# A hybrid attention layer on eight cores: dense groups of eight matmuls as one piece each in the list schedule, in place of two halves

**Profile.** How to read it: one execution, slowest core, us unless ns; L and a number is a source line. 1 busy time by engine, 2 the same in 40 slices (tenths; PEclk the granted TensorE clock), 3 DMA queues, 4 the chain that set the end, 5 groups by cost and what they waited for, 6 DMA issues and landing times.

```text
span 4734.9 us, 83003 instructions; the slowest of 8 cores (4713.3 to 4734.9 us)
## 1 busy us (share of the span) xinstructions
PE 4243.1 (90%) x27576; PEld 2091.6 (44%) x27576; DVE 2128.2 (45%) x5189; ACT 1638.8 (35%) x2117; POOL 847.8 (18%) x976
## 2 busy tenths in 40 slices
PE   4688899899978889899987988999998888899999
PEld 1344454344434445444444444544444444444444
DVE  1546654142454665314255566533335555552324
ACT  1345573101134557210123556621103455642010
POOL 2232212110132222101023222200002322220001
PEclk7799899999989989999998999999998999999999
DMA  9553227942443322533352233343334323334221
GB/s 161 145 137 102 83 80 176 217 127 76 134 121 88 101 87 80 187 81 113 82 172 81 87 97 99 95 167 96 98 98 151 91 79 95 97 103 156 90 87 69
DMA packets 258813, 531.05 MB, mean 112 GB/s; under 512 B 38816, under 2 KB 86176, under 8 KB 255584
## 3 DMA queue, kind: packets, MB, share of 16 engines
q1 hardware_dynamic: 225648, 473.38, 31.9%
q0 software_dynamic: 32752, 52.35, 7.5%
HBM read 447.32 MB, written 99.14 MB: 115 GB/s over the span
## 4 chain that ended last, share of the span: by engine, by line
PE 75%; DMA 6%; DVE 6%; issue 5%; ACT 3%; SPq 2%; POOL 1%; DVEq 0%; ACTq 0%; POOLq 0%
PE bpair L1507 38%; PE bpair L1555 13%; PE bpair L1541 5%; PE bpair L1667 5%; PE bpair L1533 4%; ACT pt L1693 3%; PE bpair L1644 3%; DMA wring<-wblk 3%; PE bpair L1638 2%; DMA h_rows<-row 2%; PE bpair L1514 1%; PE bpair L1632 1%; PE bpair L1640 1%; DVE t L1913 1%; DMA wblk_b<-wring 1%
## 5 line engine op out<-in xcount | busy, mean ns | idle before, releaser
L1507 PE MATMUL bpair<-xT,wring 128*128 128x512 bf16 x9344 | 2165.7, 387 | 136.5 <-DMA wring<-wblk 47.5
L1507 PEld LDWEIGHTS bpair<-xT,wring 128*128 128x128 bf16 x9344 | 910.3, 99 | 1250.5 <-issue 259.9
L1693 ACT ACTIVATE pt<-bpair 128x1024 bf16<-128x1024 f32 x1012 | 1008.2, 1024 | 674.4 <-PE bpair L1667 144.5
L1887 DVE TENSOR_TENSOR actv<-t,bpair 128x512 bf16<-128x512 f32 x352 | 242.1, 688 | 977.8 <-PE bpair L1507 976.3
L1761 ACT ACTIVATE t<-bpair 128x512 f32<-128x512 f32 x352 | 210.3, 597 | 1327.7 <-PE bpair L1507 1327.6
L1555 PE MATMUL bpair<-Wd,actv 128*128 128x512 bf16 x2816 | 609.1, 379 | 0.0
L1667 PE MATMUL bpair<-V,pt 128*128 128x65 bf16 x7584 | 396.9, 199 | 104.5 <-ACT pt L1693 47.4
L1667 PEld LDWEIGHTS bpair<-V,pt 128*128 128x128 bf16 x7584 | 341.6, 101 | 279.7 <-issue 190.1
L1555 PEld LDWEIGHTS bpair<-Wd,actv 128*128 128x128 bf16 x2816 | 275.5, 98 | 332.2
L1847 DVE SCALAR_TENSOR_TENSOR t<-t,bpair 128x512 f32<-128x512 f32 x256 | 176.0, 688 | 397.8 <-PE bpair L1533 393.6
L1856 DVE SCALAR_TENSOR_TENSOR row<-row,bpair 128x512 f32<-128x512 f32 x256 | 175.9, 687 | 295.5 <-PE bpair L1555 231.6
(11 more groups left out here) (122 smaller groups left out, 3184.3 us busy)
## 6 DMA issues: line engine op xcount, KB each, us to landing
wring<-wblk_b SPq DMA_DIRECT2D x839, 256.0 KB, 2.7
row<-x SPq DMA_DIRECT2D x64, 512.0 KB, 4.2
h_rows<-row SPq DMA_DIRECT2D x64, 512.0 KB, 3.2
row<-h_rows SPq DMA_DIRECT2D x64, 512.0 KB, 3.5
out<-row SPq DMA_DIRECT2D x64, 512.0 KB, 2.7
wring<-wblk POOLq DMA_DIRECT2D x81, 256.0 KB, 7.2
wblk_b<-wring SPq DMA_DIRECT2D x81, 256.0 KB, 6.8
Wd<-wd_b SPq DMA_DIRECT2D x6, 2816.0 KB, 17.6
```

What stands on the lines that cost most here:

```text
L1507: i = t.matmul(bank, w[0][:, c, :], self.xT[:, c, tc * 512:(tc + 1) * 512], start=c == 0, stop=c == 7)
L1693: a.activation(out=self.pt[self.slot(sq, i, n, 3)][:], in_=self.pair[i % 2][:], func=AF.Exp, scale=0.125).then_inc(s["a_exp"].handle, s["a ...
L1887: v.tensor_tensor(out=self.actv[:, hc, tc * 512:(tc + 1) * 512], in0=self.tslot(sq, tj)[:, tc, :], in1=self.bank[self.plan.bank["gu", p, h ...
```

**Timings so far.**

- time, median of 3 runs: 4853.43 us (4738.18 to 5225.09)
- the profiled execution: 4735.92 us
- its span, slowest core: 4734.9 us
- spans of the eight cores: 4713.3 to 4734.9 us
- TensorE matmul busy: 4243.1 us (90%), 27576 instructions
- VectorE busy: 2128.2 us (45%)
- ScalarE busy: 1638.8 us (35%)
- GpSimd busy: 847.8 us (18%)
- the chain that ended last: PE 75%, DMA 6%, DVE 6%, issue 5%, ACT 3%

**Task.**

```python
def reference(x, ...):
    m = token_mixer(x, ...)
    h = layer_norm(ALPHA * x + m, ln1_g, ln1_b)
    f = (silu(h @ w_gate) * (h @ w_up)) @ w_down
    return layer_norm(ALPHA * h + f, ln2_g, ln2_b)

def token_mixer(u, w_in, ...):
    z = u @ w_in
    qa, ka, va, qn, kc, vc, ksl, vsl, kw, vw, g_nsa, g_merge = split(z)
    # mixer A: sliding window of 128, sinks, rotary q and k
    oa = banded_attention(rope(qa), rope(ka), va, 128, sinks)
    # mixer B: compressed, selected (16 of 32 blocks of 64 keys) and window (512)
    o_cmp, p_cmp = compressed_attention(qn, compress(kc), compress(vc))
    idx = select_blocks(p_cmp)
    o_slc = selected_attention(rope(qn), rope(ksl), vsl, idx)
    o_win = banded_attention(rope(qn), rope(kw), vw, 512, None)
    gn = sigmoid(g_nsa)
    ob = gn[0] * o_cmp + gn[1] * o_slc + gn[2] * o_win
    gm = sigmoid(g_merge)
    y = gm[0] * (oa @ w_proj_a) + gm[1] * (ob @ w_proj_b)
    return y @ w_out
```

**Change tried.** Five calls of `dense` lose their last argument. `dense` has `parts=1` as its default, so each of these groups becomes one D piece of its full duration. `pe_item` issues the matmuls n0 to n1 of a piece, now always 0 to 8; the instructions themselves stay as they are, only their order among other pieces can differ, and the orders of the other engines, which come from the same schedule. The counts that `behind` uses are counts of pieces. The diff:

```diff
--- before.py
+++ after.py
@@ -377,13 +377,13 @@
         self.rset.append((kind, k, tc))
         self.set_of[kind, k, tc] = n
         a, b = ("r", n, 0), ("r", n, 1)
-        self.dense(a, 1.75, (), 2)
+        self.dense(a, 1.75, ())
         u = self.rope_use(kind, tc)
         first = [("rope table", u)]
         if kind == "kw":
             self.half(n, 0, first + [("pe", a)])
             return
-        self.dense(b, 1.75, (), 2)
+        self.dense(b, 1.75, ())
         if kind == "q" and k >= 2:
             for h in range(2):
                 zi = self.take("z")
@@ -397,7 +397,7 @@
 
     def value(self, tt):
         it = ("v", tt)
-        self.dense(it, 1.4, [("wv",)], 2)
+        self.dense(it, 1.4, [("wv",)])
         self.task("act", ("v", tt), ("v", tt), 0.75, [("pe", it)], 2)
 
     def comp(self, kv, hc):
@@ -426,7 +426,7 @@
         tj, room = self.t_slot(("y", c, fc))
         for i in range(2):
             g, p = ("g", c, fc, i), ("p", c, fc, i)
-            self.dense(g, 1.75, (), 2)
+            self.dense(g, 1.75, ())
             self.task("act", ("tg", c, fc, i, tj), ("tg", c, fc, i), 0.61, [("pe", g)] + room +
                       ([("tg", c, fc, 0)] if i else []), 2)
             self.dense(p, 0.88, [("tr", ("otr", "ab"[i], gr, q)) for gr in range(2) for q in range(4 * c, 4 * c + 4)]
@@ -455,7 +455,7 @@
         ri = self.row_user.index(("xrow", tt))
         for hf in range(2):
             it = ("c2", tt, hf)
-            self.dense(it, 1.75, [("y", tt // 4, f) for f in range(8)] if hf == 0 else [], 2)
+            self.dense(it, 1.75, [("y", tt // 4, f) for f in range(8)] if hf == 0 else [])
             self.task("dve", ("pre", tt, hf, ri), ("pre", 1, tt, hf), 0.72, [("pe", it), ("xrow", tt)] +
                       ([("pre", 1, tt, 0)] if hf else []), 2)
         self.norm(1, tt, ri)
```

**After the run.** Change in run time: +1.2%.

The changed kernel takes 4795.8 us (median of 6 runs, 4789.71 to 4799.39). Against the kernel before its ratio is 1.0116, with a 95% interval of 1.0096 to 1.0137: about 56 us slower. The four kinds of groups that became whole are `r` (projections of queries and keys), `v` (values), `g` (gates of the merge) and `c2` (output projection).

The account below looks back on a forecast made before the run. The prediction took TensorE in attention as the bound. It added 9 us of longer waits on the exponential to 4736 us, all else unchanged, giving 4745 us, with a range of 4690 to 4840 us.

Parts of the forecast that it names:

- Outside attention the change can move almost nothing: Outside attention: D has only turns to interleave with, so two halves run back to back like one piece; almost no change.
- Closed breaks are rare, and the waits on the exponential grow by a tenth, 9 us: In attention: most groups already run unbroken; TensorE's two largest waits on the exponential, 86.5 us, grow by 9 us.
- Only the order can move: In attention: same matmuls at 387 ns and same 1012 exponentials of 1024 ns; only their order can change.
- The burst: In attention: a ready P or S piece waits for at most four matmuls of the second half, 4 x 0.236 = 0.94 us.
- The other side: Strongest contrary outcome: coarser order starves ScalarE in attention, about 4840 us; chance 0.10 for slower by over 2%.
- the waits on the exponential double, 4840 us: In attention: starved ScalarE adds 86.5 us of TensorE waits, plus some clock loss; chance 0.10 for slower by over 2%.

**Why the prediction was wrong in its size.**

The prediction said 4745 us, a loss of 9 us against 4736 us, all of it in attention, with 0.85 for a change within 2%. The kernel came to 4795.8 us, 1.16% slower. That lies inside the range of 4690 to 4840 us, and the loss is some six times the one in the sum. The main cause is that two DMA loads behind attention changed places: with their old order put back, 0.0068 of the time, 32 us, were gone. The prediction had nothing for that. The rest of the loss, a ratio of 1.0048, lies in attention, where the prediction had 9 us and the profiled stretches show 30.9.

**"Outside attention the change can move almost nothing": this step failed.** It followed TensorE alone. Behind attention the kernel lost 27.9 of the 58.8 us that the two stretches sum to. The cause is shown: two loads on SyncE changed places, the last 512 KB row tile of x (tile 15), which VectorE needs at once, and the weights Wd of the SwiGLU. With whole groups the transposes of row tile 12 can no longer run between the two halves of the last `c2` group, the group's modelled end moves from 0.24 us behind the issue of row tile 15 to 0.26 us ahead of it, and the 5.6 MB of Wd go first. Row tile 15 then lands after 22.0 us and VectorE stands 18.1 us for it (sequence 3), and TensorE waits 45.5 us for VectorE in three sequences together. With the row tile put ahead again the changed kernel fell from a ratio of 1.0116 to 1.0048; with Wd put ahead in the kernel of halves, the same stretch grew by 29.5 us and attention by 2.1. In the first sequence Wd comes from GpSimd's queue, and there is no such wait.

The Trainium skill, "DMA: Bandwidth & Descriptors", section "Queues, rings and completion order", says that SyncE owns one row of rings on the 16 DMA engines, and that on each engine descriptors are consumed in ring order. The trace agrees: five loads of 512 KB into row tiles around this place in the kernel before landed 3.7 to 5.6 us after their issue, and row tile 15 behind Wd 22.0 us after it. In the kernel before two stores of 512 KB, h_rows, stood behind Wd at this place, and they took 18.0 and 19.2 us to land.

**"Closed breaks are rare, and the waits on the exponential grow by a tenth, 9 us": the mechanism was there, the term was far too small.** Breaks were rare (in the schedule of before 29 of 156 groups were interrupted), but the list scheduler decides every later piece from the state that the last one left, so one closed break reorders what follows: of the 762 places of the schedule's TensorE order in attention, 253 hold the same piece as before. Attention lost 30.9 us. Its largest wait, values for the exponential, went from 58.2 us in 80 waits to 82.1 us in 134, which is +23.9 us and +41%; the second wait on the exponential, of scores (L1638), fell from 28.3 to 22.6 us, and another wait of the values, on VectorE (L1957), from 33.2 to 22.6 us. All that TensorE stands in attention grew by 11.5 us only (320.7 to 332.2).

**"Only the order can move": this step failed too.** The prediction took the same instructions at the same time each, and priced only waits. The larger part of attention's loss is in no wait: TensorE's busy time there, as the profile counts it, rose from 2159.9 to 2177.6 us at the same granted clock of 0.92.

How much is the order and how much the whole pieces was then measured. With all groups whole and one assumed delay of the scheduler changed by 0.05 us, attention came back from 2509.1 to 2488.9 us: 20.2 us are the order that the scheduler happened to find, most of it time in which TensorE stood (329.5 to 314.7 us). Against halves at the same delay 6.1 us remain, against the kernel before 9.3 us. What stayed in each of three orders is the busy time: 2174 to 2179 us with `r`, `v` and `g` whole, against 2158 to 2160 us in three orders with these as halves. So whole `r`, `v` and `g` go with 14 to 19 us more of busy time whatever the order, which a good order can in part win back; why TensorE is busy longer with them stays open. The wholeness of `c2` is not it: alone, with the row tile first, it measured 0.9987, with 2159.6 us busy. With `r`, `v` and `g` alone whole, attention lost 14.5 us, and busy time grew by 14.4.

**The burst.** The prediction took at most 4 x 0.236 = 0.94 us for what a piece waits behind a closed break, with the busy time of a burst divided by its matmuls. Start to start it is less: the eight matmuls at 3100.36 us of the changed kernel were followed by the next group at 3102.09, which is 0.216 us each, so 0.86 us. This step was good enough; nothing hung on it.

**The other side.** The strongest slower case was "the waits on the exponential double, 4840 us". The larger of the two rows grew by 41% and the other fell, together from 86.5 to 104.7 us; half of the loss came from behind attention, where no case had looked. That case also let the clock fall with the waits; in attention it did not, being 0.92 before and after.

**What to carry to other kernels.**

Where one schedule orders all engines, a change of piece size changes every queue's order, DMA issues among them: compare the issue order of each queue in the two plans, near-ties above all, before the time is put down to the piece size. A large prefetch should carry its own rule ("behind the last small load that someone waits for"), not a modelled time that wins by 0.24 us. One wait that grew is not the loss: sum what an engine stands and what it is busy over the stretch, for each kernel; here the wait grew by 24 us, all standing by 11.5, and busy time by 17.7. And a scheduler with such ties scatters: before a variant is judged, vary an assumed delay a little; here 0.05 us moved attention with whole pieces by 20 us (with halves by 3), more than the 6 to 9 us that were left between whole pieces and halves.

**What the runs showed of the hardware.**

A 512 KB load issued 1 us behind 5.6 MB on the same queue took 22.0 us to land, against 3.7 to 5.6 us for such loads around this place in the kernel before. In three sequences the stall was 45.5 us in waits and about 28 us in time; 14 us of waits for weight blocks in the next stage were gone with it. And attention of the same instructions, in six orders, ran from 2475 to 2511 us, a spread of about 1.5% of that stretch; of this, TensorE's busy time ran from 2158 to 2179 us at a granted clock of 0.92 to 0.93.
